# One block for the Hyena filters' spectra and the recurrence over x's tokens

### Which function is being tuned?

```python
def _even_mixer(h, p, h0):
    proj = h @ p['w_in']
    gate, xa_raw, hy = ...                      # columns of proj
    hs, h_last = _rglru(xa_raw, p, h0)          # needs x's tokens
    y_a = jax.nn.gelu(gate) * (hs[0] + jnp.flip(hs[1], axis=1))
    u = _dwconv1d(hy, p['conv_b_w'], p['conv_b_b'])
    v, *gates = jnp.split(u, HYENA_ORDER + 1, axis=-1)
    kf = _hyena_filters_fft(h.shape[1], p)      # needs weights alone
    z = v
    for o in range(HYENA_ORDER):
        z = gates[o] * _fftconv(z, kf[:, o], p['filt_bias'][o])
    return jnp.concatenate([y_a, z], axis=-1) @ p['w_out'], h_last

def _rglru(xa_raw, p, h0):
    ...
    r = gate(p['lru_wr'], p['lru_br'])          # sigmoid of a small matmul
    i = gate(p['lru_wi'], p['lru_bi'])
    log_a = -LRU_C * r * jax.nn.softplus(-p['lru_lam'])[:, None, None, :]
    a = jnp.exp(log_a)
    u = jnp.sqrt(-jnp.expm1(2.0 * log_a)) * i * xa[None]
    ...                                         # h[t] = a[t] * h[t-1] + u[t], in both directions

def _hyena_filters_fft(n, p):
    ...
    hid = jnp.sin(freq[0] * (z @ p['filt_w1'] + p['filt_b1']))
    hid = jnp.sin(freq[1] * (hid @ p['filt_w2'] + p['filt_b2']))
    filt = (hid @ p['filt_w3'] + p['filt_b3']).reshape(n, HYENA_ORDER, 2, HYENA_WIDTH)
    filt = filt * window[:, None, None, :]
    ...
    return jnp.fft.rfft(kern, axis=0)
```

### Which lines change?

One function, `lru_and_filters`, holds both; each engine's program is one list with instructions of both parts in turn. The two parts have semaphores of their own and use separate banks of PSUM at first (six for the gates, two for the small network). The filters' window and sums go tile by tile rather than once over four tiles. All large tiles of this stretch are put at fixed addresses. The inverse table's load moves from the filters' block into the first convolution's, ahead of the loads of the output weights; the copy of the first Hyena input by GpSimd is dropped, as the convolutions work in place of it. The 20 semaphores of the residual and routing block are made once and counted on, rather than made anew for each of its three uses, and the expert ring's slots are placed so as to leave the output weights' slots free.

```diff
-                lru_scan(xa, T, gates, rate, state, None, cat[:, 0:CT, :])
-            with ExitStack() as hyena:
...
-                hyena_filters(spec, Kc, Ks, inv, cat[:, CT:2 * CT, :], hy[:, 0:CT, :])
...
+                lru_and_filters(xa, gates, rate, state, cat[:, 0:CT, :], spec, Kc, Ks, EVEN_AT)
...
+        def lru_and_filters(xa, gates, rate, start, total, spec, Kc, Ks, at):
...
+            GATE_BANKS, HID_BANKS = 6, (6, 7)
+            TAP_BANKS = (6, 7, 0, 1, 2, 3, 4, 5)
...
+                @block.tensor
+                def _(pe):
...
+                    for j in range(n_j):
+                        gate(0, j)
+                        if j == 0:
+                            pe.wait_ge(hidden_in.sem, 48)
+                            nc.tensor.matmul(ps[0:H, HID_BANKS[0], :], w1[:], z[:], start=True, stop=True).then_inc(f_mm.sem, 1)
+                    pe.wait_ge(f_sin.sem, 1)
+                    nc.tensor.matmul(ps[0:H, HID_BANKS[1], :], w2[:], hid[0:H, :], start=True, stop=True).then_inc(f_mm.sem, 1)
+                    for j in range(n_j):
+                        gate(1, j)
+                    pe.wait_ge(f_sin.sem, 2)
+                    pe.wait_ge(f_hid.sem, 3)
+                    pe.wait_ge(tables_in.sem, 48)
+                    for o in range(HYENA_ORDER):
+                        if o == 0:
+                            pe.wait_ge(act_out.sem, a0 + 2 * n_j)
+                        else:
+                            pe.wait_ge(f_whole.sem, 4 * o)
+                        for t in range(KT):
+                            for q in range(2):
+                                nc.tensor.matmul(taps(o, t, q), hid[:, t * P:(t + 1) * P], w3[:, (2 * o + q) * 512:(2 * o + q + 1) * 512], start=True, stop=True).then_inc(f_mm.sem, 1)
+                        pe.wait_ge(f_window.sem, KT * (o + 1))
+                        for f in range(HF):
+                            for q, src in enumerate((fsum[o], fdiff[o])):
+                                half_spectrum(spec, src, f, q, f_mm)
+
+                @block.scalar
+                def _(act):
...
+                    for j in range(n_j):
+                        gate(0, j, r, "lru_br_2")
+                    hidden(0)
+                    for j in range(n_j):
+                        gate(1, j, i_, "lru_bi_2")
+                    hidden(1)
+                    act.wait_ge(act_out.sem, a0 + 2 * n_j)
+                    for j in range(n_j):
+                        nc.scalar.activation(th[:, j, :], r[:, j, :], ACT.Tanh, scale=rate[:, 1, j:j + 1]).then_inc(*act_out.up())
+                    act.wait_ge(act_out.sem, a0 + 3 * n_j)
+                    for j in range(n_j):
+                        nc.scalar.activation(r[:, j, :], r[:, j, :], ACT.Exp, scale=rate[:, 0, j:j + 1]).then_inc(*act_out.up())
+                    for j in range(n_j):
+                        act.wait_ge(dve_out.sem, v0 + j + 1)
+                        nc.scalar.activation(th[:, j, :], th[:, j, :], ACT.Sqrt).then_inc(*act_out.up())
+                    for o in range(HYENA_ORDER):
+                        for i in range(2 * HF):
+                            even_half(o, i)
...
+                @block.vector
+                def _(dve):
...
+                    def window(o, t):
+                        for q in range(2):
+                            dve.wait_ge(f_mm.sem, 2 + 12 * o + 2 * t + q + 1)
+                            ins = V.tensor_tensor(both[:, t % 2, q, :], taps(o, t, q), win[:, t, :], ALU.mult)
+                        vlink(ins)
+                        if t == 0:
+                            vlink(V.memset(both[0:1, 0, 1, :], 0.0))
+                        V.tensor_tensor(fsum[o][:, t, :], both[:, t % 2, 0, :], both[:, t % 2, 1, :], ALU.add)
+                        V.tensor_tensor(fdiff[o][:, t, :], both[:, t % 2, 0, :], both[:, t % 2, 1, :], ALU.subtract).then_inc(f_window.sem, 1)
...
+                    def root(j):
+                        dve.wait_ge(act_out.sem, a0 + 3 * n_j + j + 1)
+                        vlink(V.tensor_tensor(h[:, j, :], r[:, j, :], r[:, j, :], ALU.mult))
+                        V.scalar_tensor_tensor(th[:, j, :], h[:, j, :], 1.0, th[:, j, :], ALU.add, ALU.mult).then_inc(*dve_out.up())
+
+                    def scan(j):
+                        dve.wait_ge(pool_out.sem, p0 + j + 1)
+                        dve.wait_ge(act_out.sem, a0 + 4 * n_j + j + 1)
+                        vlink(V.tensor_tensor(i_[:, j, :], i_[:, j, :], th[:, j, :], ALU.mult))
+                        way = slice(None, None, -1) if j >= CT else slice(None)
+                        V.tensor_tensor_scan(h[:, j, way], r[:, j, way], i_[:, j, way], start[:, j:j + 1], ALU.mult, ALU.add).then_inc(*dve_out.up())
+
+                    hidden(0, "filt_b1_2")
+                    dve.wait_ge(f_sin.sem, 1)
+                    hidden(1, "filt_b2_2")
+                    dve.wait_ge(f_sin.sem, 2)
+                    V.memset(hid[H:H + 1, :], 1.0).then_inc(f_hid.sem, 1)
+                    for t in range(KT):
+                        window(0, t)
+                    for j in range(n_j):
+                        root(j)
+                    for i in range(2 * HF):
+                        whole(0, i)
+                        scan(i)
+                    dve.wait_ge(mm_done.sem, m0 + 2 * n_j)
+                    dve.wait_ge(pool_out.sem, p0 + n_j)
+                    for t in range(KT):
+                        window(1, t)
+                    for i in range(2 * HF):
+                        scan(2 * HF + i)
+                        whole(1, i)
```

More of the change, by code:

```diff
@@ L57 @@
 SOURCE_AT, PARTS_AT = 39136, (55520, 71904)
-SQUARE_AT, ROUTE_AT = (207072, 145632, 162016), 178400
-GAIN_AT = 223456
+SLOTS_AT = (88288, 104672, 121056, 137440, 153824)
+RAW_AT, ROUTE_AT = 207072, 170208
+FIRST_W_AT = (RAW_AT, SLOTS_AT[3], SLOTS_AT[4])
+EVEN_W_AT = (RAW_AT, SLOTS_AT[1], SLOTS_AT[2])
+GAIN_AT, FEW_AT = 223456, 227552
+EVEN_AT = {"r": 104768, "i": 121152, "th": 137536, "h": 153920, "Kc": 170304, "Ks": 186688, "filters": 203072,
+           "both": 47328, "sum1": 88288, "diff1": 96576, "conv": 88288, "inv": 96480, "even": 224000}
 class Signal:
@@ L70, in up, with __init__, at @@
         return self.sem, by
+class Since:
+    def __init__(self, counter):
+        self.counter, self.base = counter, counter.n
+    def up(self, by=1):
+        return self.counter.up(by)
+    def at(self, n):
+        return self.counter.sem, self.base + n
 class Columns:
@@ L509, in first_weights, with square_weights @@
             return SplitWeights(st, [[(0, w_first[:, :, c0:c0 + n])] for c0, n, _ in first_spans])
-        def square_weights(st, w_dram):
+        def square_weights(at, w_dram):
             w = w_dram.rearrange("(k p) n -> p k n", p=P)
-            return SplitWeights(st, [[(0, w[:, :, c:c + UNIT_COLS])] for c in range(0, D, UNIT_COLS)], SQUARE_AT)
+            return SplitWeights(None, [[(0, w[:, :, c:c + UNIT_COLS])] for c in range(0, D, UNIT_COLS)], at)
         def project_first(W, hT, parts, proj, gla_q, gla_k, gla_v, gla_gl, gla_og, sums, back, reset, jobs):
@@ L1353, in take @@
                 return got
+        route_weights_here = signal("route_weights_here")
+        route_zeroed = signal("route_zeroed")
+        route_src_hi = signal("route_src_hi")
+        route_src_lo = signal("route_src_lo")
+        route_shift_done = signal("route_shift_done")
+        route_x_based = signal("route_x_based")
+        route_x_done = signal("route_x_done")
+        route_xw_done = signal("route_xw_done")
+        route_sq_done = signal("route_sq_done")
+        route_total_done = signal("route_total_done")
+        route_bias_here = signal("route_bias_here")
+        route_scored = signal("route_scored")
+        route_ms_done = signal("route_ms_done")
+        route_root_done = signal("route_root_done")
+        route_rstd_done = signal("route_rstd_done")
+        route_lg_done = signal("route_lg_done")
+        route_row_done = signal("route_row_done")
+        route_row_out = signal("route_row_out")
+        route_row_hi = signal("route_row_hi")
+        route_row_lo = signal("route_row_lo")
         class Residual:
@@ L1375, in __init__ @@
                 self.shifted = region.take("route_shifted", [P, KD])
[L1376 to L1395, removed]
+                self.weights_here = Since(route_weights_here)
+                self.zeroed = Since(route_zeroed)
+                self.src_hi = Since(route_src_hi)
+                self.src_lo = Since(route_src_lo)
+                self.shift_done = Since(route_shift_done)
+                self.x_based = Since(route_x_based)
+                self.x_done = Since(route_x_done)
+                self.xw_done = Since(route_xw_done)
+                self.sq_done = Since(route_sq_done)
+                self.total_done = Since(route_total_done)
+                self.bias_here = Since(route_bias_here)
+                self.scored = Since(route_scored)
```

(69 more changed lines are left out.)

278 lines of the change are left out of this document (123 added, 155 removed).

### Where does the old version spend its time?

The page is one execution under the profiler, slowest core; times in us unless marked ns, Lnnn a source line. Parts: engine busy times, 40 slices in busy tenths (PEclk is TensorE's granted clock), DMA queues, the critical chain, the costliest instruction groups (busy, mean ns, idle before and its releaser), DMA issues. The chain is left out here.

```text
span 3028.4 us, 42569 instructions
## 1 busy us (share of the span) xinstructions
PE 2456.7 (81%) x18448; PEld 1513.5 (50%) x18448; DVE 1306.9 (43%) x2125; ACT 601.8 (20%) x879; POOL 238.4 (8%) x159
## 2 busy tenths in 40 slices
PE   4987499988999998448555678999996877898897
PEld 3775399864555454327323463434444655344343
DVE  4877755444323233469645641121125853211212
ACT  3333411112111111342400130001003142011001
POOL 2000000021000000020112230000001022000000
PEclk7997699988999999669757789999997988999999
DMA  4580111135999995137110048999992144999996
GB/s 152 177 288 12 36 39 39 45 141 242 418 406 418 417 418 232 56 124 268 46 50 28 32 165 352 428 427 429 426 428 75 54 156 176 426 428 427 428 427 273
DMA packets 123226, 727.42 MB, mean 240 GB/s; under 512 B 11974, under 2 KB 67526, under 8 KB 86023
## 3 DMA queue, kind: packets, MB, share of 16 engines
q1 hardware_dynamic: 92920, 696.31, 56.8%
q10 hardware_dynamic: 30160, 28.97, 2.9%
HBM read 723.16 MB, written 2.10 MB: 239 GB/s over the span
## 5 line engine op out<-in xcount | busy, mean ns | idle before, releaser
L1973 PE MATMUL ps<-s_ring,s_c_XG 128*64 128x512 f32 x1280 | 354.4, 620 | 63.6 <-DMA s_ring<-in_exp_w 30.5
L334 PE MATMUL ps<-s_h_part,s_w_hi 128*128 128x512 f32 x944 | 299.7, 399 | 74.9 <-PEq L435 63.1
L1973 PEld LDWEIGHTS ps<-s_ring,s_c_XG 128*64 128x64 f32 x1280 | 119.4, 142 | 288.1 <-issue 287.0
L2085 DVE TENSOR_TENSOR s_c_hid<-ps,s_c_sil 128x512 f32<-128x512 f32 x32 | 34.3, 1072 | 514.9 <-PE ps L1973 514.9
L1973 PE MATMUL ps<-s_ring_at,s_c_XG 128*64 128x512 f32 x768 | 231.7, 608 | 20.6 <-DMA s_ring_at<-in_exp_w 15.2
L334 PEld LDWEIGHTS ps<-s_h_part,s_w_hi 128*128 128x128 f32 x944 | 181.6, 194 | 119.4 <-issue 70.0
L2014 PE MATMUL ps<-s_ring_at,s_c_hidT 128*64 128x512 f32 x768 | 223.2, 593 | 0.0
L1973 PE MATMUL ps<-s_ring,s_m_XG 128*64 128x512 f32 x768 | 222.7, 593 | 0.0
L334 PE MATMUL ps<-s_h_part,s_w_lo 128*128 128x512 f32 x472 | 187.3, 397 | 0.0
L375 DVE CUSTOM_DVE_ANT_0 s_mod_w<-s_mod_w,s_mod_silu 128x1024 f32<-128x1024 f32 x112 | 134.9, 1220 | 40.1 <-DMA s_mod_w<-in_vectors 39.9
L1973 PEld LDWEIGHTS ps<-s_ring,s_m_XG 128*64 128x64 f32 x768 | 71.1, 137 | 142.7 <-issue 141.6
(11 more groups left out here) (583 smaller groups left out, 4334.0 us busy)
## 6 DMA issues: line engine op xcount, KB each, us to landing
s_ring<-in_exp_w SPq DMA_DIRECT2D x96, 2048.0 KB, 16.1
s_ring_at<-in_exp_w SPq DMA_DIRECT2D x96, 2048.0 KB, 18.6
s_ring<-in_moe_w_gate SPq DMA_DIRECT2D x32, 2048.0 KB, 12.3
s_ring_at<-in_moe_w_down SPq DMA_DIRECT2D x32, 2048.0 KB, 12.4
s_mod_w<-in_vectors SPq DMA_DIRECT2D x112, 512.0 KB, 4.6
s_ring<-in_moe_w_up SPq DMA_DIRECT2D x16, 2048.0 KB, 12.9
s_ring_at<-in_moe_w_up SPq DMA_DIRECT2D x16, 2048.0 KB, 16.3
s_w_raw<-in_w_in ACTq DMA_DIRECT2D x21, 1024.0 KB, 7.7
```

Of the source, the lines that this page charges most:

```text
L334: last = nc.tensor.matmul(bank, w[a][:, i % 2, k, c0:c0 + P], x[b][:, k, at], start=start, stop=stop)
L1973: last = nc.tensor.matmul(ps[x * SLOTS:(x + 1) * SLOTS, bank + fh, :], XG[:, k, c0:c0 + SLOTS], w[x][:, at:at + 512], start=(k == 0), stop ...
L2085: nc.vector.tensor_tensor(hid_out[:, fh * per:(fh + 1) * per, :], ps[:, UP + fh, :].rearrange("s (p j) -> s p j", j=nj), sil[:, fh * 512:( ...
```

### What were the times without the change?

| | before |
|---|---|
| median of 3 runs | 3032.19 us |
| the profiled execution's own time | 3030.24 us |
| its span | 3028.4 us |
| TensorE matmul busy, share of the span | 2456.7 us (81%) |
| VectorE busy | 1306.9 us (43%) |
| ScalarE busy | 601.8 us (20%) |
| GpSimd busy | 238.4 us (8%) |
| mean granted TensorE clock | 0.899 |

### What was predicted before the run?

No engine bounds the stretch; two independent handover chains, 151 us together, do. Overlapped, 34 us to the taps plus 77 us for the filters give 111 us, 40 us less: 2992 us, between 2977 and 3006.

### Did it help?

Run time went down by 1.5%.

| | before | after |
|---|---|---|
| median, runs side by side | 3031.51 us (4 runs, 3024.56 to 3033.82) | 2986.80 us (4 runs, 2985.67 to 2988.31) |
| ratio, 95% interval | | 0.9852 (0.9840 to 0.9865) |
| span of the profiled execution | 3028.4 us | 2983.9 us |
| first gate matmul to first transposes of the convolution ("the stretch") | 1466.52 to 1617.66: 151.1 us | 1466.44 to 1571.91: 105.5 us |
| mean granted TensorE clock | 0.899 | 0.904 |

The kernel is 44.7 us faster by the medians and 44.5 us by the spans; the stretch that the change rewrites is 45.7 us shorter. Everything ahead of the stretch and behind it is the same within about 1 us (behind it 1410.7 us before, 1412.0 us after). So the whole gain arose where the change acts.

The account below looks back on a forecast made before the run.

Parts of the forecast that it names:

- No engine is the limit: Recurrence 58.5 us and filters 92.5 us, one behind the other: handover chains, neither needing the other's results, together 151 us.
- The filters' chain sets the length from the taps on, 77 us: Filters, taps to end: 77 us kept; tiles spare about 6 us, roots and scans falling outside gaps eat it.
- 34 us to the first taps: Start of the block to the taps, at 1500 us: two layers woven into 16 sigmoids, plus ScalarE function changes, 1.28 us each.
- The taps stay at the lower clock: Filters' taps: 13.99 us for eight matmuls; each spectrum's first quarter also stays slow, 6.62 against 3.60 us.
- The moved load of the inverse table costs nothing: Inverse table's load, moved: more than 30 us until its first use, so no cost seen.
- The way to no gain: Filters wait for roots and scans on VectorE, GpSimd slows VectorE, 40 us together; time near 3034 us; chance of same 0.03.

### Why was the prediction right?

The main cause of the gain is that the recurrence over x's tokens, which stood 58.0 us on the path by itself, now costs 19.8 us on it: the block takes 105.5 us with the recurrence in it and 85.7 us with the recurrence left out. That is 38.2 us of 45.7. With the interleaving alone undone, and every other part of the change kept, the kernel took 3019.45 us instead of 2986.80, 32.7 us more; in the traces the stretch grew by 32.3 us, although there TensorE's clock favoured that kernel by some 4 us. The second cause is the window and the sums by tiles: put alone into the kernel before, they shortened the stretch by 7.8 us and the kernel to 3023.21 us (10 runs), against 3032.25 us for the kernel before (14 runs beside them). For all other parts of the change (one block end less, the moved load, the dropped copy, the addresses) these numbers leave some 1.5 us, and behind the stretch nothing was gained (1410.7 us before, 1412.0 us after).

The forecast was 2992 us, from a stretch of 111 us; it was 105.5 us, and the kernel took 2986.80 us. The steps:

- *No engine is the limit, both parts are chains of handovers, and all of their 151 us are on the path.* Right: the stretch shrank by 45.7 us and the kernel by 44.7 us, with about the same busy time on VectorE and TensorE.
- *The filters' chain sets the length from the taps on, 77 us; what the tiles spare is eaten where roots and scans don't fit into gaps.* Right, at 75.3 us. The tiles spared 7.8 us (6 were forecast). The roots and scans made TensorE wait 4.8 us longer ahead of the second taps, and the last scan with GpSimd's two operations behind it 2.8 us longer ahead of the convolution, 7.5 us together. In the first of these the roots, with ScalarE's square roots behind them, held the first pair of spectrum outputs up until 1523.3 us, 6.4 us behind its matmuls, and the scans between the pairs kept VectorE from making that up. The rest of the difference, 1.5 us, is TensorE's clock: the first taps and the first quarter of the first spectrum took 12.83 and 5.33 us (granted 0.55 and 0.69) where the kernel before had 13.99 and 6.62, the second ones slightly more.
- *34 us to the first taps: 14 to 16 us of sigmoids, the two layers' 16 us, of which the first hides little, and two or three changes of ScalarE's function.* This term was mis-sized by 4 us: it was 30.1 us, and 29.9 in a second trace. More was hidden than forecast: in both layers the matmul and VectorE's work ran under the sigmoids, and the arguments of the two sines were ready 6.1 and 4.6 us before ScalarE came to them (1475.28 against 1481.41 us, 1489.33 against 1493.91 us). In the kernel with the recurrence left out the two layers take 16.6 us, so the 16 gates with their sigmoids and table loads added only 13.5 us to that, where 18 were forecast. Together with the 1.7 us of the step before, this is the difference between 111 and 105.5 us.
- *The taps stay at the lower clock.* In both traces of the kernel after they did, nearly throughout (first and second taps 12.83 and 14.02 us, granted clock 0.55 and 0.50). It was no safe step. The second taps took 7.13 us at a clock of 1.00 in the kernel with the interleaving undone, and in the one without roots and scans they took 7.13 us in one execution and 13.96 us in another. That the kernel after met the slow case is luck as far as the runs show; with fast second taps it would have gained a few us more (an estimate, from the 3.6 us that came through between two kernels with the same order of these instructions).
- *The moved load of the inverse table costs nothing.* Right: TensorE reads the table first at 1612.39 us, 35.9 us after the load was issued, and what it waits for there is VectorE (21.90 us; 21.73 us in the kernel before).
- *The way to no gain: VectorE's fixed order and GpSimd's work eat 40 us.* It was real and small. The order cost 4.8 us and the tail at the end of the block 2.8 us. GpSimd did slow VectorE: a scan took 1.28 us alone and 2.17 us in the two steps where GpSimd worked beside it. These are the last two scans, and the block ends with GpSimd's two operations behind the last scan, so that by the rows (an estimate) some 1.6 us of the slowing are in the 2.8 us of the tail.

```profile
1559.18 1.28 DVE L2644 TENSOR_TENSOR_SCAN s_lru_h_x<-s_lru_r_x,s_lru_state,s_lru_i_x 128x512 f32<-128x512 f32 x1
...
1562.61 2.17 DVE L2644 TENSOR_TENSOR_SCAN s_lru_h_x<-s_lru_r_x,s_lru_state,s_lru_i_x 128x512 f32<-128x512 f32 x1
...
1566.72 2.17 DVE L2644 TENSOR_TENSOR_SCAN s_lru_h_x<-s_lru_r_x,s_lru_state,s_lru_i_x 128x512 f32<-128x512 f32 x1
```

```profile
1561.89 1.81 POOL L2675 TENSOR_TENSOR s_cat<-s_cat,s_lru_h_x 128x512 f32<-128x512 f32 x1
...
1566.22 1.59 POOL L2675 TENSOR_TENSOR s_cat<-s_cat,s_lru_h_x 128x512 f32<-128x512 f32 x1
1568.97 1.27 POOL L2673 TENSOR_TENSOR s_lru_h_x<-s_lru_h_x 128x512 f32<-128x512 f32 x1 [1.16 <-DVE s_lru_h_x L2644]
1570.32 1.26 POOL L2675 TENSOR_TENSOR s_cat<-s_cat,s_lru_h_x 128x512 f32<-128x512 f32 x1
```

The Trainium skill, "SBUF — State Buffer", section "Who interferes with whom", says that a VectorE instruction with two operands in SBUF contends with a GpSimd instruction that reads SBUF. The trace agrees, by the scans of 1.28 and 2.17 us.

### What carries over to other kernels?

Two stages that need nothing of each other and leave every engine half idle can share one block; what the second then costs is found by leaving it out of the common block (here 19.8 us instead of 58.0), not from its busy time. Instructions of the filling chain that stand on an in-order engine ahead of a step of the chain that sets the length, or between two of its steps, delay it even where that engine has room on average (4.8 us here, ahead of the second taps). And a difference of two executions must be cleared of TensorE's clock first: with the roots and scans left out the stretch was 15.3 us shorter (90.2 against 105.5 us), but in a second execution at the lower clock it was 97.2 us, so that about 8 us were work and the other 7 us went with the clock.

### What did the runs show of the hardware that was not expected?

Eight float32 matmuls with 65 rows of weights, back to back for 14 us, stay at half clock in one execution and run at full clock in another, in 7.1 us, of the same program, after the same idle time of 2.01 us and the same instructions before it; the two executions were on two chips. Over the eight traces the second taps ran at half clock six times (13.44 to 14.02 us; 0.52 granted in the kernel before, 0.50 in the kernel after) and at full clock twice; the first taps took 12.07 to 13.99 us in all eight (0.58 to 0.50 granted). Matmuls with 128 rows behind them reach full clock in each trace after the first quarter of the spectrum (5.2 to 6.6 us for that quarter, 3.60 us for each later one; 1.00 granted there in the kernel after).

The Trainium skill, "TensorE: Matmul & The Clock Gate", section "What's actually happening", says that the same kernel shows a varying number of slow matmuls from run to run; the two traces of the kernel without roots and scans agree, with second taps of 14 and 7.1 us. The same section says that busy matmuls release the clock; the six rows of about 14 us of unbroken matmuls at half clock differ from that, and the rows decide. What sets the clock in those rows is open: no run here changed the number of weight rows by itself, and the one program whose two traces differ ran on two chips.
